# Hybrid encoder block on eight cores: ten experts' weights rewritten instead of nine, pieces placed further apart and through the merge, pair 1 summed over the whole comparison

## The chip, the cores and the metric

The kernel runs on the 8 cores of one Trainium2 chip. Every core computes one of the 8 sequences of the batch on its own; nothing is exchanged. Each core has TensorE (PE: matmul, with a separate track for loading weights), VectorE (DVE), ScalarE (ACT), GpSimd (POOL) and SyncE (SP), which issues DMAs only. The 16 DMA engines of a core serve all of its queues. The metric is the device time in microseconds of the slowest core.

## The reference

```python
def reference(x, ...):
        h = rms_norm(x, norm1_g[l])
        proj = jnp.einsum('bsd,dc->bsc', h, w_in[l])
        qa, ka, va, qn, kn, vn, ga, gn = jnp.split(proj, SPLIT_POINTS, axis=-1)
        ...   # rotary + QK-norm, dilated sliding-window attention in 3 head groups -> y_a
        y_a = jnp.einsum('bsc,cd->bsd', y_a.reshape(B, S, DIL_OUT), w_dil_branch[l])
        ...   # QK-norm, 2-D neighbourhood attention on the 64 x 64 token grid -> y_b
        y_b = jnp.einsum('bsc,cd->bsd', y_b.reshape(B, S, NA_WIDTH), w_na_branch[l])
        merged = jax.nn.sigmoid(ga) * y_a + jax.nn.sigmoid(gn) * y_b
        x = x + jnp.einsum('bsd,de->bse', merged, w_out[l])
        h2 = rms_norm(x, norm2_g[l])
        x = x + expert_choice_ffn(h2, w_router[l], w_gate[l], w_up[l], w_down[l])

def expert_choice_ffn(h, w_router, w_gate, w_up, w_down):
    aff = jax.nn.softmax(jnp.einsum('bsd,de->bse', h, w_router), axis=-1)
    gates, idx = lax.top_k(aff.transpose(0, 2, 1), cap)      # 16 experts, cap = 512 tokens each
    ...
    a = jnp.einsum('becd,edf->becf', xin, w_gate)
    u = jnp.einsum('becd,edf->becf', xin, w_up)
    y = jnp.einsum('becf,efd->becd', jax.nn.silu(a) * u, w_down)
    ...
```

A sequence has 4096 tokens of width 1024; x and all weights are float32.

## The kernel before, in words

The program is written by hand, engine by engine: each stage has one function per engine (B_pe, B_act, B_pool, ...), each engine runs its functions in order, and semaphores tie them together. Nothing is planned by a scheduler; the order on each queue is the order of the loops.

**Stages.** A and the first segment of the projection (AB_*): the norm of x, its transposes, and values. The projection (B_*): the chunks of w_in (256 columns, loaded in pairs and cast to bf16 by GpSimd's queue, `load_wpair`), with kinds 'd' (dilated q and k: norm and rotary), 'n' (neighbourhood q and k: norm), 'v' and 'g' (gates: sigmoid). The results for q, k and the gates go through a ring `stg` of 7 tiles of [128, 1024] and are stored by SyncE to qkT and sgT in HBM; before a tile is written again, `stg_free` waits for its store. The dilated attention (C_*), the neighbourhood attention (D_*). The merge (E_*): for each of 128 items, 8 blocks of 512 tokens with 16 each, TensorE makes both branch products in psE (lines 1410 and 1412), VectorE multiplies them with the gates (1347, 1348), GpSimd adds them into mT (1310); 20 items later TensorE makes the output product of a tile of 128 tokens in psX (1395), VectorE adds x to it (1337), x1 is stored, normed, transposed and routed (1320 to 1448), one tile for every four items. SyncE loads x for it (1299, two buffers xt2), stores x1 and h2 (1294, 1290). The routing (F_*) finds for experts 0 and 1 the 512th largest affinity by 7 rounds of a 16-way search. The experts (G_*): 16 experts in order, each with gate and up products (1865), transposes of the gathered tokens of the next (1805), and the down product (1878).

**Weights of the experts.** w_gate, w_up and w_down are float32 in HBM and needed in bf16 in SBUF. A DMA that casts is issued by GpSimd (queue q0). For the experts in the list PRE the weights are rewritten ahead of time: `convert` (lines 235 and 237) copies one piece of 128 rows of one matrix from HBM to a bf16 scratch tensor wcv in HBM, 24 pieces for an expert, `N_CONV` = 24 x len(PRE). `convert_next(e, n)` issues the next n pieces. For an expert in PRE, `G_load` is issued by SyncE from wcv (line 1740), after a wait for all N_CONV pieces; for one that isn't, it is issued by GpSimd in float32 (line 1742).

**Where pieces are issued**, all by GpSimd: in B_pool, where every item adds PACE of its kind to `due` and a piece is issued each time it reaches 4.4, behind a wait for that item's product; in C_pool, one for every second window of 48 (from the third); in D_pool, one for every third group of 128 (from the fourth), and then all that are left. E_pool issues none.

**The search of the experts.** Pair p (experts 2p and 2p + 1) is searched in 7 rounds. VectorE compares the affinities of both experts with 15 middles (`S_count_dve`), TensorE sums over partitions (`S_total_pe`), VectorE picks the next interval (`S_pass_dve`). Pairs 0 and 1 compare in two halves, each with its own count of f_half, and TensorE sums each half in four products of 120 columns (line 1603). Later pairs compare in one (line 1551), reduce on VectorE, and TensorE sums 30 columns (1606), waiting on f_cnt. Pair 1 is searched beside the products of expert 0.

## Time and profile before

| | us |
|---|---|
| median of 3 runs (lowest to highest) | 2145.64 (2143.09 to 2147.2) |
| the profiled execution's own time | 2146.5 |
| its span on the slowest core (core 2) | 2144.8 |
| spans of cores 0 to 7 | 2116.2, 2141.2, 2144.8, 2129.5, 2120.8, 2142.9, 2141.6, 2127.4 |

| busy, core 2 | us | share |
|---|---|---|
| PE | 1946.8 | 91% |
| DVE | 1123.6 | 52% |
| ACT | 1034.2 | 48% |
| POOL | 594.6 | 28% |

The profile is one execution, shown for its slowest core unless another is named. Its 40 slices are 53.6 us each. DMA share is the mean busy share of the 16 DMA engines of the core; packets of several queues can be in flight on one engine at once, so that it can exceed 1. Granted clock is that of TensorE, 1.00 being 2.4 GHz and 0.50 being 1.2 GHz. q0 is GpSimd's queue (pieces, casting loads, gathers, scatters), q1 is SyncE's, q10 ScalarE's.

### The profile page before, as it was taken

The page shows a single profiled execution, that of the slowest core. Times are in us where ns is not written, and L with a number is a line of the kernel's source. Part 1 is how long each engine was busy: PE and PEld are TensorE (multiplying, and loading weights), DVE is VectorE, ACT ScalarE, POOL GpSimd, SP SyncE. Part 2 cuts the span into 40 slices and gives each one's busy share as a digit, 9 for nine tenths or more (in the row PEclk, how much of TensorE's full clock was granted, in tenths as well). Part 3 has the DMA queues.
Part 4 walks back from the last instruction along what each step waited for, and adds up shares of the span by engine and source line. Part 5 has one row for each costly group of instructions (what it writes and reads, how often), then busy time and mean ns, then how long its engine had stood idle before and what let it go on. Part 6 is the DMA issues. An engine that isn't in the chain of part 4 may idle for free.

```text
span 2144.8 us, 42926 instructions; the slowest of 8 cores (2116.2 to 2144.8 us)
## 1 busy us (share of the span) xinstructions
PE 1946.8 (91%) x14242; PEld 1063.8 (50%) x14242; DVE 1123.6 (52%) x1995; ACT 1034.2 (48%) x1691; POOL 594.6 (28%) x680
## 2 busy tenths in 40 slices
PE   5999998999989998877789998289999999999997
PEld 4964443448434445544356665144444444444443
DVE  3659895452000057788677775656565544646111
ACT  5557777782323357789736656122222222222231
POOL 4336663111111110112153331104323333233221
PEclk9999999999999978889899999599999999999999
DMA  9749999999898798879976754727999999999994
GB/s 246 209 69 139 131 140 144 131 149 157 176 150 162 141 184 196 187 121 193 135 188 244 249 205 172 254 105 167 192 198 232 177 235 192 202 218 184 235 163 82
DMA packets 124837, 378.12 MB, mean 176 GB/s; under 512 B 14544, under 2 KB 41296, under 8 KB 107984
## 3 DMA queue, kind: packets, MB, share of 16 engines
q0 software_dynamic: 58688, 170.69, 53.9%
q1 hardware_dynamic: 65072, 192.11, 30.8%
q10 hardware_dynamic: 864, 12.58, 1.5%
q8 instruction: 121, 1.98, 0.4%
q14 instruction: 92, 0.75, 0.1%
HBM read 395.00 MB, written 157.29 MB: 258 GB/s over the span
## 4 chain that ended last, share of the span: by engine, by line
PE 76%; DVE 7%; issue 5%; ACT 5%; DMA 4%; POOL 2%; DVEq 0%; ACTq 0%; another core or an unknown queue 0%; POOLq 0%; SPq 0%
PE ps_psG L1865 20%; PE ps_psA L512 17%; PE ps_psG L1878 10%; PE ps_psA L508 6%; PE ps_psX L1395 5%; PE ps_psE L1412 2%; PE ps_sps L892 2%; PE ps_yd L923 2%; ACT sb_ptn L1189 2%; DMA sgT<-sb_stg 2%; DMA qkT<-sb_stg 1%; PE ps_tpF L1383 1%; DMA sb_wbf<-w_in 1%; POOL sb_t L720 1%; PE ps_psE L1410 1%
## 5 line engine op out<-in xcount | busy, mean ns | idle before, releaser
L512 PE MATMUL ps_psA<-sb_hT,sb_wbf 128*128 128x512 bf16 x2304 | 527.1, 381 | 18.4 <-DVE sb_stg L680 11.4
L1865 PE MATMUL ps_psG<-sb_xinT,sb_wgu 128*128 128x512 bf16 x2048 | 450.9, 380 | 1.0 <-DVE sb_xinT L1933 1.0
L512 PEld LDWEIGHTS ps_psA<-sb_hT,sb_wbf 128*128 128x128 bf16 x2304 | 225.4, 98 | 282.6 <-issue 24.7
L1865 PEld LDWEIGHTS ps_psG<-sb_xinT,sb_wgu 128*128 128x128 bf16 x2048 | 196.4, 98 | 233.7 <-issue 3.1
L1903 ACT ACTIVATE sb_sa<-ps_psG 128x512 f32<-128x512 f32 x128 | 76.4, 597 | 339.6 <-PE ps_psG L1865 339.6
L1878 PE MATMUL ps_psG<-sb_wdn,sb_actT 128*128 128x512 bf16 x1024 | 225.1, 380 | 1.3 <-DVE sb_actT L1957 1.2
L1957 DVE TENSOR_TENSOR sb_actT<-sb_sa,ps_psG 128x512 bf16<-128x512 f32 x128 | 86.9, 687 | 243.2 <-PE ps_psG L1865 241.5
L1769 POOL DMA_INDIRECT out<-sb_yst,sb_idx_all x64 | 103.5, 1618 | 254.4 <-ACT sb_yst L1922 186.6
L1005 DVE TENSOR_TENSOR sb_pt<-sb_pt,sb_cstb 128x768 bf16<-128x768 bf16 (+2 forms) x64 | 38.4, 606 | 255.4 <-ACT sb_pt L951 255.0
L1878 PEld LDWEIGHTS ps_psG<-sb_wdn,sb_actT 128*128 128x128 bf16 x1024 | 98.7, 98 | 117.9 <-issue 3.0
L1922 ACT ACTIVATE sb_yst<-ps_psG,sb_gate_all 128x512 f32<-128x512 f32 x128 | 87.9, 687 | 141.6 <-PE ps_psG L1878 141.6
L1759 POOL DMA_INDIRECT sb_xg<-h,sb_idx_all x64 | 93.8, 1466 | 219.3 <-DVE sb_idx_all L1707 189.6
L508 PE MATMUL ps_psA<-sb_wbf,sb_hT 128*128 128x256 bf16 x1280 | 146.8, 275 | 8.0 <-DMA sb_wbf<-w_in 5.3
L623 ACT ACTIVATE sb_stg<-ps_psA 128x512 bf16<-128x512 f32 x128 | 75.9, 597 | 152.1 <-PE ps_psA L512 137.1
L508 PEld LDWEIGHTS ps_psA<-sb_wbf,sb_hT 128*128 128x128 bf16 x1280 | 130.4, 111 | 18.6 <-issue 9.2
L720 POOL TENSOR_TENSOR sb_t<-sb_qnb,sb_cosT 128x512 f32<-128x512 bf16 x96 | 111.7, 1163 | 76.1 <-DVE sb_stg L694 70.2
L1310 POOL TENSOR_TENSOR sb_mT<-sb_m,sb_m 128x256 bf16<-128x256 f32 x128 | 92.0, 728 | 141.4 <-DVE sb_m L1348 141.1
L641 ACT ACTIVATE sb_rstd<-sb_lnb 128x512 f32<-128x512 f32 x160 | 100.8, 630 | 33.7 <-DVE sb_stg L680 10.0
L1395 PE MATMUL ps_psX<-sb_WO,sb_mT 128*128 128x512 bf16 x512 | 115.7, 379 | 0.0
L629 ACT ACTIVATE sb_sqb<-ps_psA 128x512 bf16<-128x512 f32 x160 | 95.5, 597 | 41.4 <-PE ps_psA L512 35.4
L951 ACT ACTIVATE sb_pt<-ps_sps 128x1024 bf16<-128x1024 f32 (+2 forms) x96 | 88.5, 928 | 41.5 <-PE ps_sps L892 26.8
L1436 ACT CAST sb_h2b<-sb_h2f 128x1024 bf16<-128x1024 f32 x32 | 66.2, 2069 | 80.6 <-DVE sb_h2f L1325 80.6
(153 smaller groups left out, 2992.0 us busy)
## 6 DMA issues: line engine op xcount, KB each, us to landing
sb_wgu<-wcv SPq DMA_DIRECT2D x36, 1024.0 KB, 16.3
sb_xt<-x SPq DMA_DIRECT2D x64, 512.0 KB, 6.8
qkT<-sb_stg SPq DMA_DIRECT2D x80, 256.0 KB, 13.0
wcv<-w_gate POOLq DMA_DIRECT2D x72, 256.0 KB, 11.5
wcv<-w_up POOLq DMA_DIRECT2D x72, 256.0 KB, 9.0
wcv<-w_down POOLq DMA_DIRECT2D x72, 256.0 KB, 9.3
sb_wdn<-wcv SPq DMA_DIRECT2D x18, 1024.0 KB, 19.1
sgT<-sb_stg SPq DMA_DIRECT2D x64, 256.0 KB, 5.7
```

The source lines that it names most:

```text
L508: ins = e.matmul(ps[:, 0:CW], lhsT=tok(hT[:, c, :]), rhs=wb_[:, c, :], start=(c == 0), stop=(c == 7))
L512: ins = e.matmul(ps[:], lhsT=wb_[:, c, j * 128:(j + 1) * 128], rhs=hT[:, c, tb * 512:(tb + 1) * 512], start=(c == 0), stop=(c == 7))
L629: e.activation(out=sqb[q % 3][:], in_=ps[:], func=AF.Square).then_inc(b_sq, 1)
L641: e.activation(out=rstd[q % 2][:], in_=lnb[q % 2][:], func=AF.Exp, scale=-0.5).then_inc(b_rstd, 1)
L720: e.tensor_tensor(out=t1[d % 2][:], in0=qnb[d % 3][:], in1=cosT[:, tb * 512:(tb + 1) * 512], op=ALU.mult).then_inc(b_t1, 1)
L951: e.activation(out=pt[i % 4][:, :, f:t], in_=sps[i % 2][:, :, f:t], func=AF.Exp, scale=0.125).then_inc(c_exp, 1)
L1310: e.tensor_tensor(out=mT[tb % 2][:, ob, hf * 256:(hf + 1) * 256], in0=m1[q % 2][:], in1=m2[q % 2][:], op=ALU.add).then_inc(e_mT, 1)
L1395: ins = e.matmul(psX[ch][:], lhsT=mT[tb % 2][:, c, a * 128:(a + 1) * 128], rhs=WO[:, c, ch * 512:(ch + 1) * 512], start=(c == 0), stop=(c ...
L1759: e.indirect_dma_start(out=xg[s_][:], out_offset=None, in_=h2_d, in_offset=bass.IndirectOffsetOnAxis(ap=idx_all[:, x, sc:sc + 1], axis=0)) ...
L1769: e.indirect_dma_start(out=out_d, out_offset=bass.IndirectOffsetOnAxis(ap=idx_all[:, x, sc:sc + 1], axis=0), in_=yst[sc][:], in_offset=Non ...
L1865: ins = e.matmul(psG[i % 5][:], lhsT=wgu[2 * k_ + q % 2][:, c, f * 128:(f + 1) * 128], rhs=xT[:, c, :], start=(c == 0), stop=(c == 7))
L1878: ins = e.matmul(psG[i % 5][:], lhsT=aT[:, fc, sc * 128:(sc + 1) * 128], rhs=wdn[k_][:, fc, ch * 512:(ch + 1) * 512], start=(fc == 0), sto ...
```

## The change

An expert (3) is added to PRE, so there are ten of 24 pieces: 240. In B_pool a piece is due at 5.0 instead of 4.4. The call that issues all that is left moves from the end of D_pool to the end of E_pool, and E_pool issues one piece after the addition of every third item from the sixth. For pair 1 the comparison is one instruction over both experts, counted on f_cnt, and TensorE sums it in four products of 240 columns; pair 0 is left as it was. The index of f_cnt for later pairs moves by one pair.

```diff
@@ -113,7 +113,7 @@
 GV_COL = {'qa': 0, 'ka': 1, 'qn': 2, 'kn': 3}
 CW = 256
 
-PRE = [0, 1, 2, 4, 6, 8, 10, 12, 14]
+PRE = [0, 1, 2, 3, 4, 6, 8, 10, 12, 14]
 
 K = 1024
 
@@ -720,8 +720,8 @@
                         e.tensor_tensor(out=t1[d % 2][:], in0=qnb[d % 3][:], in1=cosT[:, tb * 512:(tb + 1) * 512],
                                         op=ALU.mult).then_inc(b_t1, 1)
                     due += PACE[kd]
-                    if due >= 4.4:
-                        due -= 4.4
+                    if due >= 5.0:
+                        due -= 5.0
                         e.wait_ge(b_mm, n + 1)
                         convert_next(e, 1)
 
@@ -1123,7 +1123,6 @@
                     e.wait_ge(d_mul, 64)
                     for c in range(8):
                         e.dma_start(out=WO[:, c, :], in_=wo_d[c * 128:(c + 1) * 128, :]).then_inc(wo_ld, 16)
-            convert_next(e, N_CONV)
 
         def D_pv(e, n, part, blk, fresh, first, last):
 
@@ -1309,6 +1308,9 @@
                         e.wait_ge(e_px, 8 * (tb - 1))
                     e.tensor_tensor(out=mT[tb % 2][:, ob, hf * 256:(hf + 1) * 256], in0=m1[q % 2][:], in1=m2[q % 2][:],
                                     op=ALU.add).then_inc(e_mT, 1)
+                    if q >= 4 and q % 3 == 0:
+                        convert_next(e, 1)
+            convert_next(e, N_CONV)
 
         def E_dve(e):
             e.wait_ge(g2_ld, 16)
@@ -1544,9 +1546,12 @@
         def S_count_dve(e, p, r):
 
             if p <= 1:
-                for h in range(2):
+                for h in range(2 if p == 0 else 0):
                     e.tensor_tensor(out=cmpb[:, h], in0=affT[:, 2 * p + h, None, :].to_broadcast([128, N_MID, NT]),
                                     in1=mid[:, h, :, None].to_broadcast([128, N_MID, NT]), op=ALU.is_ge).then_inc(f_half, 1)
+                if p == 1:
+                    e.tensor_tensor(out=cmpb[:], in0=affT[:, 2:4, None, :].to_broadcast([128, 2, N_MID, NT]),
+                                    in1=mid[:, :, :, None].to_broadcast([128, 2, N_MID, NT]), op=ALU.is_ge).then_inc(f_cnt, 1)
             else:
                 step(e, e.tensor_tensor(out=cmpb[:], in0=affT[:, 2 * p:2 * p + 2, None, :].to_broadcast([128, 2, N_MID, NT]),
                                         in1=mid[:, :, :, None].to_broadcast([128, 2, N_MID, NT]), op=ALU.is_ge))
@@ -1591,14 +1596,18 @@
 
         def S_total_pe(e, p, r):
 
-            if p > 1:
-                e.wait_ge(f_cnt, N_ROUND * (p - 2) + r + 1)
+            if p >= 1:
+                e.wait_ge(f_cnt, N_ROUND * (p - 1) + r + 1)
             if r == 0 and p:
                 e.wait_ge(g_cs, 2 * p)
                 e.wait_ge(f_sl, p)
-            if p <= 1:
+            if p == 1:
+                for q in range(4):
+                    ins = e.matmul(tot8, lhsT=ones_b, rhs=cmpb[:].rearrange("p e k (q i) -> p (e k) q i", q=4)[:, :, q, :],
+                                   start=(q == 0), stop=(q == 3))
+            elif p == 0:
                 for h in range(2):
-                    e.wait_ge(f_half, 2 * (N_ROUND * p + r) + h + 1)
+                    e.wait_ge(f_half, 2 * r + h + 1)
                     for q in range(4):
                         ins = e.matmul(tot8[:, 8 * N_MID * h:8 * N_MID * (h + 1)], lhsT=ones_b,
                                        rhs=cmpb[:, h].rearrange("p k (q i) -> p k q i", q=4)[:, :, q, :], start=(q == 0), stop=(q == 3))
```

## Rows read from the trace of the kernel before

**Rows 1.** The page: core 2's span, and TensorE's busy tenths in 40 slices.
```profile
span 2144.8 us, 42926 instructions; the slowest of 8 cores (2116.2 to 2144.8 us)
...
PE   5999998999989998877789998289999999999997
```

**Rows 2.** The view of the cores: span and granted clock.
```profile
core 1: 2141.2 us, clock 0.953
...
core 5: 2142.9 us, clock 0.955
```

**Rows 3.** L512 of cores 0 and 2, L1412: ns, first and last start us.
```profile
L512 PE MATMUL ps_psA<-sb_hT,sb_wbf x2253: 377/379/631, 127.0 to 744.5; 128*128 128x512 bf16 x188
...
L512 PE MATMUL ps_psA<-sb_hT,sb_wbf x2304: 376/379/632, 127.4 to 763.1; 128*128 128x512 bf16 x192
...
L1412 PE MATMUL ps_psE<-sb_attnT,sb_PB x512: 271/273/273, 1075.9 to 1304.0; 128*128 128x256 bf16 x171
```

**Rows 4.** Windows, TensorE, core 1 then 2: busy us (records), clock, DMA share, GB/s.
```profile
340.00:400.00 60.00, 51.49 (x232) 0.94 1.09 151
580.00:625.00 45.00, 41.12 (x177) 0.92 0.88 149
...
340.00:400.00 60.00, 48.62 (x219) 0.91 1.04 145
580.00:625.00 45.00, 37.97 (x167) 0.92 0.93 153
```

**Rows 5.** Core 2: waits (total, times, longest) and chain (start, us).
```profile
DVE sb_stg L680 <- DMA qkT<-sb_stg: 16.3, 2, 13.7
ACT sb_stg L623 <- DMA sgT<-sb_stg: 15.0, 2, 8.2
...
346.65 31.06 DMA qkT<-sb_stg
...
578.63 33.23 DMA sgT<-sb_stg
```

**Rows 6.** Queue q0 (packets, MB, share) of 855:872, 200:300; window of the merge.
```profile
q0 software_dynamic: 64, 0.52, 23.7%
...
q0 software_dynamic: 3744, 7.28, 65.0%
...
1120.00:1300.00 180.00, 180.00 (x1522) 121.19 (x1521) 134.15 (x277) 107.53 (x162) 66.46 (x93) 1.00 0.65 228
```

**Rows 7.** Merge timeline (start, us), and landing of an x load from 1243.2:1251.
```profile
1200.27 0.74 SPq L1299 DMA_DIRECT2D sb_xt<-x  x1
...
1213.40 1.51 DVE L1337 TENSOR_TENSOR sb_x<-ps_psX,sb_xt 128x512 f32<-128x512 f32 x2
...
sb_xt<-x SPq DMA_DIRECT2D x1, 512.0 KB, 11.9
```

**Rows 8.** GpSimd in the merge (page), both lines' durations; loads after it.
```profile
L1310 POOL TENSOR_TENSOR sb_mT<-sb_m,sb_m 128x256 bf16<-128x256 f32 x128 | 92.0, 728 | 141.4 <-DVE sb_m L1348 141.1
...
L1310 POOL TENSOR_TENSOR sb_mT<-sb_m,sb_m x128: 719/727/740, 1078.2 to 1307.3; 128x256 bf16<-128x256 f32 x128
...
L235 POOL DMA_DIRECT2D wcv<-w_gate x72: 486/491/568, 137.0 to 1024.2; - x72
...
1344.95 2.94 SPq L1740 DMA_DIRECT2D sb_wgu<-wcv  x4
```

**Rows 9.** Neighbourhood stage: a stall (timeline) and its window.
```profile
1032.72 0.49 PE L1166 MATMUL ps_spn<-sb_q2b,sb_k2b 64*128 64x372 bf16 x2 [6.34 <-issue]
...
1000.00:1090.00 90.00, 65.78 (x916) 38.74 (x916) 67.34 (x132) 58.97 (x93) 21.84 (x40) 0.89 1.02 150
```

**Rows 10.** Timeline: comparison of pair 1; line of later pairs.
```profile
1404.86 1.23 DVE L1548 TENSOR_TENSOR sb_cmpb<-sb_affT,sb_mid 128x480 bf16<-128x480 f32 x2 [0.17 <-DVE sb_mid L1542]
...
L1551 DVE TENSOR_TENSOR sb_cmpb<-sb_affT,sb_mid x42: 1147/1158/1159, 1457.5 to 1950.0; 128x960 bf16<-128x960 f32 x42
```

**Rows 11.** Expert stage timeline: the only long wait for a gather.
```profile
1847.34 1.05 PE L1805 MATMUL ps_tpG<-sb_cstb,sb_xg 128*128 128x128 bf16 x16 [2.64 <-DMA sb_xg<-h,sb_idx_all]
```

## The prediction

> **What bounds the kernel now.** I read the views in this order: the page, the cores, the lines that mark the stages, the windows where TensorE falls short, the waits and the chain there, then the DMA queues. The page shows a TensorE that is busy nearly everywhere: of 40 slices of 53.6 us most are 9, with an 8 at the 7th and the 12th, 7s in the neighbourhood stage and a 2 at routing [rows 1]. So what a core loses is a list of short holes, and the question is which of them the DMA engines make. The stage marks of core 2 are: projection 127.4 to 763.1 us (line 512), merge from 1075.9 to about 1344 us (line 1412 and the first load behind it) [rows 3, 8]. Core 0 does the same projection in 617.5 us instead of 635.7 [rows 3]. That difference of 18.2 us is what is to be explained, since the slowest core is the time, and cores 1 and 5 stand only 3.6 and 1.9 us behind core 2 [rows 1, 2].
>
> The windows give it. In 340:400 core 2's TensorE is busy 48.62 of 60 us and in 580:625 37.97 of 45: 11.4 + 7.0 = 18.4 us idle. The granted clock is 0.91 and 0.92 there, which is worth at most 60 x 0.09 + 45 x 0.08 = 9.0 us more (part of it falls on idle time). The DMA share stands at 1.04 and 0.93. Core 1 has the same two holes, 8.5 + 3.9 = 12.4 us and at most 7.2 us of clock [rows 4]. The waits name the cause: VectorE waited 13.7 us for a store of qkT and ScalarE 8.2 us for one of sgT; the chain has these two stores at 31.06 and 33.23 us each [rows 5]. They are stores from the ring of seven staging tiles, late because SyncE's queue shares the DMA engines with the pieces of expert weights that GpSimd issues. So in these places the projection is bound by DMA, elsewhere by TensorE.
>
> **Fewer pieces beside the projection (PACE).** The items after the first segment sum to 96 x 2.3 + 64 x 2.1 + 64 x 0.9 + 128 x 1.8 = 643.2 of due time. At 4.4 that is 146 pieces, at 5.0 it is 128: 18 fewer, 12% fewer at any place. What one piece (0.262 MB written) costs the 16 engines: in 855:872, nearly alone, q0 took 23.7% of 17 us for 0.52 MB, so 2.0 us; in 200:300 it took 65.0 us for 7.28 MB, so 2.34 us [rows 6]. Before the first hole the load runs from about 297 us, so 64 us with 64/4.2 = 15.2 pieces, then 13.5. That is 1.7 x 2.34 = 4.1 us of engine time returned. SyncE's stores live from what q0 leaves, about half of the engines, so the late store comes some 8 us earlier: 31 becomes 23. The hole of 11.4 us shrinks to about 3. Before the second hole (556 to 612 us) 13.3 pieces become 11.8, 1.5 x 2.2 = 3.3 us, 6 to 7 us of landing: the hole of 7.0 nearly closes. The low clock comes after these holes, so most of its 9.0 us goes too, but the part in idle time is not won twice. I take 18 of the 27.4 us for core 2 and in the same ratio (two thirds) 13 of 19.6 us for core 1. Bounds: 0, if weight loads alone make the holes, and 27 and 20 us if they close. **Sum: core 2 at 2127, core 1 at 2128, core 5 as core 2, so some -16.5 us on the slowest.**
>
> **Attention stages.** The 23 and 42 pieces there are issued as before. Only their numbers shift. Removed are the 5 that were issued in a block after the last of them. They ended beside the first merge items, where the psX products have not begun; I count 0, bounds -2 and 0.
>
> **41 pieces in the merge, 6 behind it.** q = 6, 9, ..., 126 is 41 pieces; 128 + 23 + 42 + 41 = 234 of 240, so 6 are left for the end (the "about 44" is 41 or 47 by how one counts). GpSimd's issue: 0.49 us each, after the addition of the same item; GpSimd is busy 92.0 and idle 141.4 us over the 128 additions, 1.1 us per item [rows 8]. What is queued behind an issue is the next addition, and for that VectorE waits with its third product and TensorE with psE. 0.49 fits in 1.1: 0 us; if it did not, 41 x 0.49 = 20 us. DMA: line 1412 takes 228.1 us for 128 items [rows 3], 1.8 us each; the first 20 have no output products beside them and are quicker, the others I put at 1.95, so one piece per 5.9 us. That adds 2.0/5.9 = 0.34 to 2.34/5.9 = 0.40 to a DMA share of 0.65 [rows 6]: 0.99 to 1.05. The merge becomes a stage with full DMA engines. What depends on it: the load of x for tile t + 2 is issued at 1200.27 and read at 1213.40, so it has 13.1 us, and lands in 11.9 us in a gate load's shadow now [rows 7]. There it will be late by 0 to 3 us, six times; VectorE then stands, and with it psE after its two banks. TensorE is 180.00 of 180 us busy in this window [rows 6], so nothing is there to absorb it but the buffers. I take +3 us, bounds 0 and the rival below.
>
> The last 6 pieces are issued after the addition at 1307.3 us; 6 x 2.34 = 14 us plus a landing gives about 1327 us. SyncE's wait for all pieces stands ahead of its first weight load at 1344.95 us [rows 8]: 18 us of cover, cost 0. If the cover is gone, the load of expert 0's weights moves, which is hidden under routing until that too is used up.
>
> A row of the neighbourhood stage speaks against this move. TensorE stood 6.34 us with no one to wait for ("issue") at 1032.72 us, in a window of DMA share 1.02 and 916 products in 90 us [rows 9]. The Trainium skill, Runtime: NRT & Kernel Launch, Instruction fetch mechanics, says that the sequencer streams its program in 16 KiB blocks by a DMA queue of its own, and that crossing a block is "mostly hidden". By that rule such holes would not be there at all, the merge would have none either, and the sum would stay; by the row a full DMA stage costs 6 us at a time, and four such holes would make it +24. The row and the rule differ here, the row decides for that stage. For the merge I take 0, because its product rate (1522 in 180 us, 8.5 per us) is below that stage's (10.2 per us) [rows 6, 9], and keep the 24 us as part of the slower case.
>
> **Expert 3 in bf16.** Its six loads go from GpSimd's queue (casting) to SyncE's. SyncE passes them in order between experts 2 and 4, on waits that are met in that order. In the expert stage TensorE waits for DMA once at length, 2.64 us for a gather [rows 11]; a queue with one casting expert less may end that. -1 us on the slowest core, bounds -2.6 and 0.
>
> **Pair 1 in one comparison.** Two halves take 1.23 us together, the whole (as later pairs do) 1.158 us [rows 10]. TensorE sums 4 x 240 columns instead of 8 x 120, the same columns. Where it waits for the comparison (rounds 0 and 1) it can no longer start with the first half: at most 0.4 us twice, less 7 x 0.07 won. 0 us, bounds -0.5 and +0.8.
>
> **How the numbers follow.** -16.5 + 3 - 1 = -14.5 us on a span of 2144.8 gives 2130.3 us. The profiled run was 2146.5, so 1.7 us lie around the span: 2132.0. The median 2145.64 is 0.9 below that run: 2131.1, so 2131.
>
> **Rivals.** (a) The holes of the projection stay, since each begins with a weight load of 1 MB cast on the same queue and not with the pieces. For it: such a load asks for the work of four pieces at once, ahead of the next pieces. Against: core 0 has the same loads and yet a projection 18.2 us shorter [rows 3], so the depth of the holes hangs on a small margin, and 18 pieces are more than that. It gives 2145 + 3 - 1 = 2147, within 0.2%. Chance 0.16.
> (b) The merge becomes bound by DMA. Place: x loads and gate loads of the merge; VectorE waits for x, TensorE for VectorE. Price: at 2.34 us per piece the engines are asked for 1.05 of their time, and where full queues also make SyncE's own transfers dearer by a tenth (0.65 to 0.71), 1.11; over 41 x 5.9 = 241 us that is 27 us. With it 2131 - 3 + 27 = 2155. It decides for slower from 1.09 on (21 us): 14.5 won and 4.3 needed beyond, plus my 3. The holes of rows 9 have the same sign and size (24 us). Against it: q0 alone had 65% of the engines in 200:300, and TensorE's slices there are 9s [rows 1, 6]; and the x loads have 13.1 us. Chance 0.20.
> (c) Both holes close, the clock with them, and the merge hides all: -22 on the slowest core, 2124 and down to 2119. Chance 0.16.
> (d) The change doesn't do what it says: the due rule doesn't thin the pieces since GpSimd is late anyway. In the waits of GpSimd its pieces wait for TensorE's products, not for the queue, so no: 0.02, at (a)'s time.
> My forecast, 2126 to 2139: 0.46.
>
> A difference under 0.2%, 4.3 us, is about what a measurement of this kernel cannot tell from none. Faster: 0.46 + 0.16 and a little of (a) = 0.63; within: 0.17; slower: 0.20. The range reaches from (c) to (b): 2117 to 2155.
>
> **What would show it.** Right: TensorE busy over 56 of 60 us in the window of the first hole and full in the second; qkT's longest wait under 5 us; line 512 ending below 750 us on all cores; merge from first 1412 to the loads at 268 to 272 us, with a DMA share near 1.0, x loads landing under 14 us; six pieces in a block near 1290 us and the first weight load at its old distance. Wrong: the same two holes (a); a merge of 285 us or more, with VectorE's line 1337 waiting for x or TensorE's issue holes in it (b).

## The result and the profile after

The kernel after takes 2175.61 us (median of 4 runs, 2174.46 to 2178.91), the kernel before 2145.35 us beside it: a ratio of 1.0163, 95% interval 1.0139 to 1.0187. It is slower by 30 us. I had predicted 2131, with a range of 2117 to 2155. Some executions fall into a second state, in which the cores of one die show a lower granted clock and take some per cent longer; medians and ratios in this document are of executions outside it, and the projection given for nine at 4.7 is that of the cores whose clock had not fallen.

The page of the kernel after, to be read against [rows 1]: span, TensorE's busy tenths, and the lines of the chain that ended last. In slices 22 to 24 (1141 to 1304 us) the three 9s of before are 8, 7 and 8, and a load of x, which was not among the lines of the chain before, is 6% of it.

```profile
span 2172.9 us, 42706 instructions; the slowest of 8 cores (2151.8 to 2172.9 us)
...
PE   5999999999999988777788788469999999999997
...
PE ps_psG L1874 20%; PE ps_psA L512 13%; PE ps_psG L1887 10%; PE ps_psA L508 6%; DMA sb_xt<-x 6%; POOL sb_t L720 4%; PE ps_psX L1397 3%; DVE sb_stg L694 3%; ACT sb_ptn L1188 2%; PE ps_sps L892 2%; PE ps_yd L923 2%; PE ps_psE L1414 1%; DMA sb_wbf<-w_in 1%; DVE sb_ydsum L996 1%; PE ps_tpG L1814 1%
```

Cut at the first product of each stage (lines 512, 892, 1166, 1412), at the last copy of the routing logits, at the first gate product of the experts and at the end of the last down product, the two profiled executions compare so:

| us | before, 8 cores | after, 8 cores | before, core 2 | after, core 6 (slowest) | difference |
|---|---|---|---|---|---|
| projection | 617.8 to 636.0 | 611.2 to 613.6 | 636.0 | 611.5 | -24.5 |
| dilated attention | 154.8 to 158.1 | 157.2 to 165.0 | 155.7 | 162.7 | +7.0 |
| neighbourhood attention | 146.6 to 160.8 | 152.4 to 157.5 | 156.8 | 156.8 | 0 |
| merge | 267.7 to 269.9 | 300.7 to 318.8 | 268.0 | 318.8 | +50.8 |
| routing | 54.6 to 55.4 | 54.6 to 55.3 | 54.9 | 54.9 | 0 |
| experts | 729.8 to 734.7 | 729.4 to 735.3 | 734.3 | 729.6 | -4.7 |

The sum is +28.6, the spans differ by 28.1. The projection won more than I had counted, the merge lost it and more.

**Projection.** Line 512 and the windows of the two holes on core 2, after (to be read against [rows 3, 4, 5]); the last line is its only wait for a store of qkT. A window's row gives the busy us (records) of TensorE, of its weight loads, of VectorE, ScalarE and GpSimd, then the granted clock, the DMA share and GB/s:

```profile
L512 PE MATMUL ps_psA<-sb_hT,sb_wbf x2304: 376/379/379, 125.7 to 738.1; 128*128 128x512 bf16 x192
```

```profile
340.00:400.00 60.00, 59.28 (x276) 26.81 (x275) 25.91 (x36) 51.95 (x92) 9.37 (x17) 1.00 1.02 151
580.00:625.00 45.00, 45.00 (x210) 20.34 (x208) 0.00 (x0) 15.63 (x27) 5.37 (x10) 1.00 0.98 173
```

```profile
DVE sb_stg L680 <- DMA qkT<-sb_stg: 3.0, 1, 3.0
```

Both holes are closed (0.7 us idle of 105, where it was 18.4) and the clock with them is 1.00. The DMA share is about as high as before (1.02 and 0.98 against 1.04 and 0.93), so the share alone doesn't tell whether a store comes late.

**Merge.** Core 6: the window 1120 to 1320 us, its queues, and the median landing of its transfers:

```profile
1120.00:1320.00 200.00, 168.19 (x1328) 111.74 (x1347) 119.57 (x247) 94.32 (x142) 72.07 (x110) 0.93 0.88 220
```

```profile
q1 hardware_dynamic: 8847, 26.91, 40.8%
q0 software_dynamic: 1797, 7.34, 26.9%
q10 hardware_dynamic: 656, 9.44, 19.5%
...
sb_sg<-sgT ACTq DMA_DIRECT2D x4, 2048.0 KB, 18.5
```

and what its engines waited for in the whole merge, with the loads of x in the chain (start, us):

```profile
DVE sb_x L1339 <- DMA sb_xt<-x: 49.8, 8, 9.3
...
PE ps_psE L1412 <- DVE sb_m L1350: 38.6, 21, 7.9
ACT sb_h2b L1438 <- DMA h<-sb_h2b: 28.5, 5, 9.3
...
PE ps_psX L1397 <- issue: 0.8, 4, 0.2
```

```profile
1110.76 17.54 DMA sb_xt<-x
...
1148.60 20.42 DMA sb_xt<-x
...
1188.73 18.07 DMA sb_xt<-x
...
1225.56 20.93 DMA sb_xt<-x
...
1266.38 20.21 DMA sb_xt<-x
```

The first of these loads in the chain, at 1082.75 us, took 17.04 us, so six loads took 17.0 to 20.9 us. They are the exceptions: the median x load issued in the window lands in 7.6 us (6.1 in the same window of the kernel before, core 2).

One of them in the timeline: the gate load, a piece and the x load leave within 1.2 us, and VectorE, which wants x, stands 9.31 us.

```profile
1147.41 0.33 ACTq L1093 DMA_DIRECT2D sb_sg<-sgT  x1
1147.63 0.52 POOL L235 DMA_DIRECT2D wcv<-w_up  x1
...
1148.60 1.71 SPq L1298 DMA_DIRECT2D sb_xt<-x  x1
...
1169.39 1.29 DVE L1339 TENSOR_TENSOR sb_x<-ps_psX,sb_xt 128x512 f32<-128x512 f32 x2 [9.31 <-DMA sb_xt<-x]
```

That is once per block of 16 items, some 40 us apart. VectorE waits 49.8 us for x; TensorE, behind it, waits 38.6 us for VectorE, and 4.5 us on the same core of the kernel before. The rest of the merge's growth is the clock. Core 6, the whole merge, before and after, and 5 us behind the stall shown above:

```profile
1072.40:1340.10 267.70, 251.89 (x2081) 167.48 (x2110) 186.43 (x385) 150.28 (x227) 91.94 (x128) 1.00 0.62 211
...
1058.60:1377.40 318.80, 265.42 (x2081) 173.19 (x2110) 186.30 (x387) 149.97 (x227) 114.66 (x175) 0.94 0.86 214
```

```profile
1170.00:1175.00 5.00, 3.34 (x16) 2.46 (x18) 3.24 (x10) 2.53 (x6) 2.62 (x4) 0.54 0.81 285
```

The merge grew by 51.1 us on this core: TensorE was idle for 37.6 us more (15.8 before, 53.4 after), and the same 2081 records took 13.5 us more. In the 5 us behind the stall the granted clock is 0.54, so TensorE ran most of them at the lower level, 1.2 GHz, after it had stood still; from 1175 to 1200 us it is back at 1.00. Over the eight cores the merge grew by 40.4 us on average, 27.9 of them idle and 12.5 slower products. So a late x load costs its wait and, behind that, some us of TensorE's clock; the prediction counted this for the projection's holes but had no term for it in the merge.

It is the place and the mechanism of rival (b). A piece costs 26.9% of 200 us / 27 pieces issued = 2.0 us of 16 engines, at the low end of my two figures. What I hadn't counted in the forecast is that the gate loads get dearer beside them: 19.5% of 200 us for 9.44 MB is 4.1 us per MB; in the same window of the kernel before it was 13.4% for 10.49 MB, 2.6 us per MB.

### The profile page after: what moved, and what is told of

It is laid out like the page before. It is cut to its first block, busy times and chain, and to the rows that moved or that the text cites. A ratio compares the mean times of both kernels' runs of the same rounds, so it can differ in the third digit from the quotient of the medians.

```text
span 2172.9 us, 42706 instructions; the slowest of 8 cores (2151.8 to 2172.9 us)
## 1 busy us (share of the span) xinstructions
PE 1948.3 (90%) x14058; PEld 1071.0 (49%) x14214; DVE 1122.6 (52%) x1988; ACT 1034.5 (48%) x1691; POOL 605.4 (28%) x698
## 3 DMA queue, kind: packets, MB, share of 16 engines
q10 hardware_dynamic: 864, 12.58, 2.3%
## 4 chain that ended last, share of the span: by engine, by line
PE 65%; DVE 9%; DMA 8%; issue 6%; ACT 5%; POOL 5%; DVEq 0%; SPq 0%; POOLq 0%; ACTq 0%
PE ps_psG L1874 20%; PE ps_psA L512 13%; PE ps_psG L1887 10%; PE ps_psA L508 6%; DMA sb_xt<-x 6%; POOL sb_t L720 4%; PE ps_psX L1397 3%; DVE sb_stg L694 3%; ACT sb_ptn L1188 2%; PE ps_sps L892 2%; PE ps_yd L923 2%; PE ps_psE L1414 1%; DMA sb_wbf<-w_in 1%; DVE sb_ydsum L996 1%; PE ps_tpG L1814 1%
## 5 line engine op out<-in xcount | busy, mean ns | idle before, releaser
L512 PE MATMUL ps_psA<-sb_hT,sb_wbf 128*128 128x512 bf16 x2253 | 520.0, 379 | 3.0 <-DVE sb_stg L680 0.4
L512 PEld LDWEIGHTS ps_psA<-sb_hT,sb_wbf 128*128 128x128 bf16 x2304 | 225.1, 98 | 261.6 <-issue 0.8
L1887 PE MATMUL ps_psG<-sb_wdn,sb_actT 128*128 128x512 bf16 x992 | 220.1, 379 | 3.1 <-DVE sb_actT L1966 1.4
```

Source lines behind the costliest of these rows:

```text
L512: ins = e.matmul(ps[:], lhsT=wb_[:, c, j * 128:(j + 1) * 128], rhs=hT[:, c, tb * 512:(tb + 1) * 512], start=(c == 0), stop=(c == 7))
L1887: ins = e.matmul(psG[i % 5][:], lhsT=aT[:, fc, sc * 128:(sc + 1) * 128], rhs=wdn[k_][:, fc, ch * 512:(ch + 1) * 512], start=(fc == 0), sto ...
```

## The experiments

All lengths are those of the stages as cut above, over the 8 cores of one profiled execution; the merge repeats far better than whole times (267.7 to 269.9 us over all cores of before, small pieces, pair 1 alone and nine at 4.7) and carries the argument. "Before beside it" is the median of the kernel before in the same series; the ratio is not the quotient of the two medians. Small gate loads has one such run, so no ratio.

| run | experts | pieces in merge | merge, us | median | before beside it | ratio (95%) |
|---|---|---|---|---|---|---|
| after | 10 | 41 + 6 | 300.7 to 318.8 | 2175.61 | 2145.35 | 1.0163 (1.0139 to 1.0187) |
| small pieces | 8 | 41 of 16 rows | 268.5 to 269.9 | 2136.42 | 2145.58 | 0.9965 (0.9926 to 1.0004) |
| x in four buffers | 10 | 41 + 6 | 293.4 to 309.6 | 2172.61 | 2145.58 | 1.0093 (1.0043 to 1.0143) |
| nine in gaps | 9 | 23 | 270.9 to 274.6 | 2137.53 | 2145.58 | 0.9930 (0.9888 to 0.9972) |
| pair 1 alone | 9 | 0 | 268.5 to 269.6 | 2136.80 | 2145.58 | 0.9938 (0.9884 to 0.9991) |
| ten in gaps | 10 | 40 + 7 | 299.0 to 315.3 | 2170.24 | 2151.04 | 1.0103 (0.9988 to 1.0217) |
| nine in shadow | 9 | 23 | 268.4 to 287.1 | 2142.78 | 2151.04 | 0.9968 (0.9917 to 1.0020) |
| nine at 4.7 | 9 | 15 | 267.9 to 269.0 | 2135.59 | 2151.04 | 0.9971 (0.9915 to 1.0027) |
| pace alone | 9 | 23 in a block ahead | 300.1 to 311.7 | 2167.77 | 2151.04 | 1.0104 (0.9990 to 1.0219) |
| nine, four buffers | 9 | 23 | 267.8 to 270.1 | 2133.59 | 2137.56 | 0.9954 (0.9917 to 0.9990) |
| small gate loads | 10 | 41 + 6 | 277.5 to 281.5 | 2141.23 (one run) | 2137.56 | |
| none in dilated | 8 | 22 | 269.5 to 274.1 | 2148.51 | 2137.56 | 1.0022 (0.9987 to 1.0056) |
| thirty in gaps | 9 | 30 | 278.8 to 284.9 | 2143.92 | 2137.56 | 1.0018 (0.9981 to 1.0056) |

My theory after the result: the merge asks the DMA engines for more than they give, so x and the stores of h2 come late. Its rivals: GpSimd's issues delay the additions; the lead of the x load is too short; it is the coincidence of a piece with a gate load and an x load, whatever the volume.

**Small pieces.** The 41 issues stay in their places, but copy 16 rows in place of 128 (to a scratch tensor of their own; eight experts rewritten).

```diff
-PRE = [0, 1, 2, 3, 4, 6, 8, 10, 12, 14]
+PRE = [0, 1, 2, 4, 6, 8, 10, 12]
...
-                        convert_next(e, 1)
+                        k = q // 3 - 2
+                        e.dma_start(out=small_d[k], in_=wd_d[3, k * 16:k * 16 + 16, :]).then_inc(cv_st, 16)
```

> Edit: eight experts are rewritten (3 and 14 left out), so that the projection, the dilated and the neighbourhood stage issue all 192 pieces at the new pace; in the merge GpSimd issues 41 DMAs at the same places as the change, but of 16 rows instead of 128, into a scratch tensor that nothing reads (an eighth of the bytes). Traffic theory (the merge is slow because a full piece beside a gate load makes the x loads late): merge 268 to 272 us as before, against 301 to 319 in the change. Issue theory (GpSimd's 0.49 us per DMA, or its descriptors, hold up the additions): merge stays at 290 us or more. Both: projection 611 to 614 us on every core as in the change, against 618 to 636 before. Sum if the traffic theory holds: slowest core about 2125 us, plus what the experts cost with eight of them read by casting loads, 0 to 25 us.

The merge is 268.5 to 269.9 us, that of the kernel before. 41 issues on GpSimd cost nothing; the 0 of my prediction for them holds. (The expert stage took up to 763.6 us on core 3, so the whole is no measure. None in dilated, with the same eight experts rewritten, has at most 740.2, so this length is not put down to the number of experts.)

**x in four buffers.** The load of x goes out 8 items earlier, into a ring of four.

```diff
-        xt2 = ring_at("xt2", M_X, 2, [128, D], F32)
+        xt2 = ring_at("xt2", M_V1, 4, [128, D], F32)
...
-                t = tile_at(u, 16)
+                t = tile_at(u, 8)
-                    if t >= 2:
-                        e.wait_ge(e_x1, 2 * t - 2)
+                    if t >= 4:
+                        e.wait_ge(e_x1, 2 * t - 6)
```

> Edit: the changed kernel with four buffers for x in the merge instead of two, each load issued eight items earlier, so that a load has 28 us instead of 13 before it is read; the pieces are all as in the change. Traffic theory in the form that the two x buffers are the limit: the 18 to 21 us landings are covered, merge 270 to 280 us, whole kernel 2125 to 2140 us. Bandwidth theory (the 16 DMA engines are simply full, any buffer only moves the wait): merge stays above 295 us, with VectorE or ScalarE waiting for the stores of x1 and h2 instead, whole kernel 2165 us or more.

VectorE's wait for x is gone (one of 1.4 us is left, on core 6) and the merge is only 7 to 9 us shorter. Core 2's waits for DMA in the merge show where it went, to the stores:

```profile
ACT sb_h2b L1438 <- DMA h<-sb_h2b: 76.2, 13, 11.0
DVE sb_x L1339 <- DMA out<-sb_x: 18.3, 6, 4.1
```

A lateness that moves to the next transfer in line is a sign of volume, not of a lead too short.

**Nine in gaps.** Nine experts, so 23 pieces in the merge, placed in the second half of each block, after the gate load has landed.

```diff
-PRE = [0, 1, 2, 3, 4, 6, 8, 10, 12, 14]
+PRE = [0, 1, 2, 4, 6, 8, 10, 12, 14]
...
-                    if q >= 4 and q % 3 == 0:
+                    if q % 16 in (8, 11, 14):
```

> Edit: the changed kernel with nine experts rewritten as before (expert 3 left out), so that 23 pieces are left for the merge instead of 47, three in each block of 16 items, at the items 8, 11 and 14, behind the gate load that is issued at item 2 of each block. Coincidence theory (a piece costs only where it meets the 2 MB gate load): x loads land in under 13 us, merge 268 to 272 us, whole kernel 2120 to 2130 us. Bandwidth theory (each piece costs its share of the merge wherever it stands): half of the 33 to 51 us that the change lost, merge 284 to 292 us, whole kernel about 2145 us.

The merge is 270.9 to 274.6 us, between my two cases and near the first. The ratio says 0.7% faster than before. Pair 1 alone, in the same series, has 0.9938 with no stage that gained, so a difference of this size is not clear of the noise. Core 6, the same window and its queues:

```profile
1120.00:1320.00 200.00, 194.07 (x1621) 127.06 (x1620) 140.05 (x283) 120.06 (x182) 72.79 (x107) 1.00 0.87 243
```

```profile
q1 hardware_dynamic: 11631, 35.32, 54.2%
q0 software_dynamic: 1440, 4.46, 17.1%
q10 hardware_dynamic: 587, 8.41, 14.5%
```

The DMA share, 0.87, is that of the kernel after (0.88), with TensorE busy 194 of 200 us instead of 168. The same share stands over a merge that loses 3 us on this core and over one that loses 51: once transfers are late, the stage stretches and the share no longer tells how much is asked for.

**Pair 1 alone**, on the kernel before: the edits of the two functions of the search.

```diff
+                if p == 1:
+                    e.tensor_tensor(out=cmpb[:], in0=affT[:, 2:4, None, :].to_broadcast([128, 2, N_MID, NT]),
+                                    in1=mid[:, :, :, None].to_broadcast([128, 2, N_MID, NT]), op=ALU.is_ge).then_inc(f_cnt, 1)
```

> Edit: the kernel before with the comparison and the sums of pair 1 changed alone. My theory: nothing that can be measured, -0.5 to +0.8 us, expert stage 730 to 735 us. Rival (TensorE loses its start on the first half in every round): up to +0.4 us in each of seven rounds, +2.8 us, still below 0.2%.

The expert stage is 729.4 to 732.8 us, against 729.8 to 734.7 before. The ratio's interval ends just under 1, but no stage shows a gain that can be given to the edit; I count it as nothing.

**Ten in gaps.** Volume against coincidence, first side: the pieces of the kernel after, none beside a gate load's start.

```diff
-                    if q >= 4 and q % 3 == 0:
+                    if q % 16 in (7, 9, 11, 13, 15):
```

> The kernel after with the same ten experts; 40 pieces in the merge as before, but none beside a gate load: with items 7, 9, 11, 13 and 15 of each 16, and 7 behind the last item. If the merge (300.7 to 318.8 us in the kernel after) is long because a piece meets a gate load and an x load at once, it falls to 275 to 285 us here, x loads land under 14 us, and the kernel is near 2145. If the volume of the pieces fills the DMA engines, the merge keeps 297 us or more (the stall moves to the stores of x1 and h2 in the second half of each block) and the kernel is at 2165 to 2175. I give the volume 0.6.

299.0 to 315.3 us: nothing is won. Core 7 waits 39.5 us for x in 7 waits and 28.5 us for the store of h2 in 7. At this volume the place doesn't matter.

**Nine in shadow.** Second side: 23 pieces, all beside the gate loads.

```diff
-                    if q >= 4 and q % 3 == 0:
+                    if q % 16 in (2, 4, 6):
```

> Nine experts, 23 pieces in the merge as in the run with nine experts, but inside the shadow of the gate loads: with items 2, 4 and 6 of each 16 in place of 8, 11 and 14. Same volume, other place. If coincidence is what counts, the merge grows from 270.9 to 274.6 us to 285 to 295, with x loads landing at 16 to 20 us, and the kernel stands at 2150 to 2158. If only volume counts, the merge stays at 271 to 277 us and the kernel at 2139. I give coincidence 0.6.

Four cores stay at 268.4 to 269.7 us, four are at 278.6 to 287.1 (core 2, the longest, waits 24.5 us for x in 9 waits; core 3, at 269.7, 3.2 us in 2). The 285 to 295 I gave was reached on one core only, yet the effect is there in this one profile: place matters near the limit, by up to 18 us on some cores, against at most 7 in the gaps. Why four cores escape it is not known.

**Nine at 4.7.** Fewer pieces for the merge by more in the projection.

```diff
-                    if due >= 5.0:
-                        due -= 5.0
+                    if due >= 4.7:
+                        due -= 4.7
...
-                    if q >= 4 and q % 3 == 0:
+                    if q % 16 in (9, 13):
```

> Nine experts, a piece due at 4.7 in the projection (136 pieces in place of 128), 15 pieces in the merge, with items 9 and 13 of each 16. If the merge's loss is about 4 us for 23 pieces in its gaps, it is 268 to 272 us here; the projection is 611 to 613 us if the step from 4.4 to 5.0 had room to spare, and 615 to 622 with the holes of the kernel before half open if it had not. Whole: 2133 to 2138 in the first case, 2138 to 2144 in the second.

The merge takes 15 pieces for nothing. The projection is 611.3 to 620.6 us on cores 0 to 3, 6 and 7, and core 2 waits 9.7 us again for a store of qkT (3.0 in the kernel after): the holes begin to open again between 5.0 and 4.7. So 128 pieces are what the projection carries; the 18 taken out of it were not too many.

**Pace alone**, the most telling one: the kernel before with 5.0 in place of 4.4 and nothing else. The 23 pieces that are left go out in one block at the end of the neighbourhood attention, as its 5 did.

```diff
-                    if due >= 4.4:
-                        due -= 4.4
+                    if due >= 5.0:
+                        due -= 5.0
```

> The kernel before with one edit: a piece due at 5.0 in the projection. Nine experts, the 23 pieces that are left issued in one block at the end of the neighbourhood attention, none in the merge. If the prediction's first step holds by itself, all projections take 611 to 613 us and the slowest core gains 16 us less what the attention stages give back: 4 to 6 us if the dilated attention is slower whenever all cores enter it together (157 to 164 us), none if that comes from something else in the other runs. The block is 23 x 2.0 = 46 us of all engines at the start of the merge: 0 if it ends ahead of the first x loads, 5 to 15 us if not. Whole: 2132 to 2137 if it is covered, 2140 to 2150 if not.

The projection is 611.0 to 612.1 us on every core, and the merge 300.1 to 311.7, nearly as bad as with 47 pieces spread, and 32 to 43 us longer than before where I expected 5 to 15 at worst. Core 7, window 1050 to 1140 us, its queues, the landings, and two of its waits for x:

```profile
1050.00:1140.00 90.00, 57.18 (x430) 35.81 (x427) 43.27 (x100) 20.03 (x32) 36.83 (x59) 0.83 1.00 158
```

```profile
q0 software_dynamic: 2270, 7.39, 72.7%
q1 hardware_dynamic: 1395, 4.58, 17.7%
...
sb_xt<-x SPq DMA_DIRECT2D x6, 512.0 KB, 29.1
wcv<-w_gate POOLq DMA_DIRECT2D x8, 256.0 KB, 26.0
wcv<-w_up POOLq DMA_DIRECT2D x8, 256.0 KB, 49.4
wcv<-w_down POOLq DMA_DIRECT2D x8, 256.0 KB, 72.8
```

```profile
1098.68 1.29 DVE L1337 TENSOR_TENSOR sb_x<-ps_psX,sb_xt 128x512 f32<-128x512 f32 x2 [9.88 <-DMA sb_xt<-x]
...
1121.91 1.29 DVE L1337 TENSOR_TENSOR sb_x<-ps_psX,sb_xt 128x512 f32<-128x512 f32 x2 [16.07 <-DMA sb_xt<-x]
```

While a pile stands on GpSimd's queue, that queue takes 72.7% of the engines and all of SyncE's transfers have 17.7%: x lands in 29.1 us, where it took 7.3 on core 7 in the same window of the kernel before. Behind 1165 us no core waits for x at all. The block is not absorbed by the items without output products; those are over at 1079 us, the pile at about 1140 (q0's share falls from 68.2% in 1130:1140 to 9.9% in 1140:1160). So with nine experts the 23 pieces that the slower pace leaves over cost 32 to 43 us as a block and 3 to 7 in the merge's gaps. Nine experts with the pieces at every third item, as the kernel after has them, were not run, so how much of its loss the tenth expert alone makes is argued from the volume and not shown.

**Nine, four buffers**: the two edits together.

> The run with nine experts and 23 pieces in the second half of each block, with four buffers for x in place of two and each load issued 8 items earlier. In that run the merge was 270.9 to 274.6 us with two small waits: x (6.9 us) and the store of h2 (10.4 us). If the engines have room over and only the lead of the x load is short, the merge falls to 268 to 271 us and the kernel to 2136. If earlier x loads push the stores out, as they did with ten experts, nothing is won: 270 to 275 us, 2139. I give the second 0.6.

The merge is 267.8 to 270.1 us, that of the kernel before, with the projection at 611.5 to 613.5. Near the limit the longer lead does help; I had given that 0.4. The ratio is 0.9954 (0.9917 to 0.9990): faster, but by no more than pair 1 alone showed without a cause. This is the version I would keep. By the ratio it can't be told from nine in gaps, whose interval overlaps; by the merge it is 3 to 4 us better.

**Small gate loads.** All 47 pieces, but the gate loads of blocks 2 to 7 bring 0.25 of 2 MB; those blocks multiply with gates of an earlier one.

```diff
+            n = 16 if tb < 2 else 2
-            e.dma_start(out=sg[tb % 2][:],
-                        in_=sgT_d[tb]).then_inc(sg_ld[tb % 2], 16)
+            e.dma_start(out=sg[tb % 2][:, 0:n],
+                        in_=sgT_d[tb][:, 0:n]).then_inc(sg_ld[tb % 2], 16)
```

> The kernel after, all 240 pieces in their places, but the gate loads of blocks 2 to 7 bring an eighth of their 2 MB (the other gates of the block are those of an earlier block). That takes 6 x 1.8 MB from the merge, of which 12.6 MB cost 50 us of the 16 engines in the kernel after. If the merge of the kernel after (300.7 to 318.8 us) is long because the engines are asked for more than they have, it falls by 30 us or more, to 268 to 280 us, and the kernel to 2135 to 2145. If the pieces themselves stop something other than the engines (an order on GpSimd's queue, a wait for a piece), it stays above 295 us. I give the volume 0.85.

277.5 to 281.5 us, 23 to 37 us less (30 on the eight cores' average), by taking bytes off another queue and touching no piece. By itself this edit also shortens the load that a piece and an x load meet. But ten in gaps took the pieces away from that meeting at the same volume and won nothing, so the two together show volume as the cause. Whether the limit is the 16 engines or the memory behind them no run separates: a piece reads 512 KB and writes 256 KB in HBM. Core 4's window and queues:

```profile
1120.00:1320.00 200.00, 190.15 (x1570) 126.21 (x1592) 137.56 (x280) 114.97 (x173) 83.39 (x129) 0.99 0.94 218
```

```profile
q1 hardware_dynamic: 10758, 32.69, 55.5%
q0 software_dynamic: 2803, 9.38, 34.5%
q10 hardware_dynamic: 621, 1.11, 3.7%
```

**None in dilated.** Is the longer dilated attention due to its pieces? Eight experts, none issued there, 22 in the merge's gaps.

```diff
             for w in range(3, NWIN, 2):
                 e.wait_ge(c_win, w)
-                convert_next(e, 1)
```

> Eight experts rewritten, 128 pieces in the projection, none in the dilated attention, 42 in the neighbourhood attention, 22 in the merge's gaps. It asks whether the dilated attention's 157 to 164 us (154.8 to 158.1 in the kernel before) comes from its 23 pieces. If so it is 150 to 155 us on all cores here; if it comes from all eight cores entering it together, with the pieces having no part, it stays at 157 to 164. Merge 270 to 274 us. The whole hangs on expert stages with eight casting experts, 730 to 764 us each, so it isn't a measure: 2130 to 2150.

161.4 to 165.2 us on all cores: no, the pieces are not the cause. They are gone, the DMA share of the stage is 0.60 where it was 0.81 in the kernel after, and it is not shorter. Core 0's waits of line 892 there:

```profile
PEld ps_sps L892 <- issue: 10.6, 8, 3.7
PE ps_sps L892 <- issue: 6.4, 2, 3.3
```

In the kernel before, core 2 has 5.6 and 1.9 us of them; in the kernel after, core 6 has 11.6 and 6.9. TensorE stands there with nothing to wait for that the profile shows. Over all its lines and the eight cores these waits of TensorE average 2.9 us in the dilated attention before (1.0 to 5.4) and 6.9 after (3.9 to 8.4). The stage grew by 5.4 us on average, 2.1 of them busy time at a slightly lower clock (0.81 to 0.80) and the rest idle time, which these waits more than fill.

**Thirty in gaps.** 5.3 in the projection (121 pieces), 30 in the merge.

```diff
-                    if due >= 5.0:
-                        due -= 5.0
+                    if due >= 5.3:
+                        due -= 5.3
...
-                    if q >= 4 and q % 3 == 0:
+                    if q % 16 in (8, 10, 12, 14):
```

> Nine experts, a piece due at 5.3 in the projection (121 pieces), so 30 in the merge, with items 8, 10, 12 and 14 of each 16. It fills the row of loads: 0 pieces 268, 15 pieces 268, 23 pieces 271 to 275, 47 pieces 301 to 319 us. If the engines' spare time is a threshold (0.35 x 268 = 94 us against 2.06 us a piece and 24 us that the other transfers grow by), 30 pieces are 62 + 15 us and still fit: 273 to 279 us. If each piece past 15 costs its engine time on the path, 30 pieces cost 15 x 2.1 = 31 us more than none: 295 us or over. The projection is 611 to 613 us, no shorter than at 5.0. Whole: 2140 to 2146 in the first case.

278.8 to 284.9 us, above the first case and far under the second. The row of loads is then: 0 and 15 pieces 268 to 270 us, 23 pieces 271 to 275, 30 pieces 279 to 285, 47 pieces 301 to 319. It bends at about 20 pieces, and behind that each piece costs from the middle of 23 (273) to the middle of 30 (282) 1.3 us, from there to 47 (310) 1.6 us.

## Why the prediction was wrong

The step that failed is "I take +3 us" in the paragraph on 41 pieces in the merge. It was 31 to 51 us, core by core.

- **The demand was well estimated, its meaning was not.** I had 0.99 to 1.05 of the engines. By the rows of after: 0.65 x 268 = 174 us of other transfers, 47 x 2.0 = 94 us of pieces, and 12.58 MB x 1.5 us = 19 us by which the gate loads grew: 287 us, 1.07 of 268. I called that "a stage with full DMA engines" and then gave it 3 us, as if everything up to 1.0 were free and only the end of one x load counted. The runs put the limit lower: with 15 pieces (174 + 30 = 204 us, 0.76) nothing is lost. With 23 it is 174 + 46 and 11 for the gates (14.5% of 200 us for 8.41 MB, 3.4 us per MB), so 231 us or 0.86, and 3 to 7 us are lost; with 30 it is 11 to 17. Small gate loads fit in: 174 + 94 less 11.0 MB x 2.6 = 29 us is 239 us, 0.89, and 9 to 13 us are lost. These demands are estimates, added up from shares of other windows.
- **Each late transfer was priced as one tile's delay.** I counted an x load late by 0 to 3 us, six times. On core 6 it landed six times in 17.0 to 20.9 us instead of 11.9, and VectorE waited up to 9.3; behind such waits TensorE's products also ran for a while at the lower clock, 13.5 us in all. Once the engines are behind, the delay doesn't stay with the one load in the gate load's shadow: ten in gaps and four buffers show it moving to the next transfer in line.
- **Rival (b) had it**, place and mechanism, with 27 us at a demand of 1.11 and a chance of 0.20. It was too low by half for the slowest core, since it took the engines as usable to 1.0. At the 0.88 that the window shows, 287 us of demand take 326 us; at 1.0 they take 287. The slowest core's 318.8 and the eight cores' mean of 309 lie between. What I held against it ("q0 alone had 65% of the engines in 200:300, and TensorE's slices there are 9s") is a stage where hardly any transfer is on TensorE's path. "TensorE is 180.00 of 180 us busy", which stands under the +3 us, should have raised that term: where no slack is left, any lateness ends on the path.
- **Six pieces behind**: right, routing and the experts' first products kept their distance (54.6 to 55.3 us). **GpSimd's issues** 0: right (small pieces). **The instruction holes of [rows 9]** as a part of the slower case: they did not come; TensorE's longest wait for issue at its output products in the merge of after is 0.2 us. The Trainium skill, Runtime: NRT & Kernel Launch, Instruction fetch mechanics, calls the crossing of a program block "mostly hidden". The merge agrees (0.2 us). In the dilated attention the waits for issue more than doubled (2.9 to 6.9 us on average), but no run shows whether they are such crossings.
- **Fewer pieces in the projection**: the mechanism was right, the size too small. Core 2 went from 636.0 to 612.7 us (-23.3, I took 18 of at most 27.4), core 1 by 17.1 (I took 13 of 19.6), core 5 by 21.5. All cores now take 611.2 to 613.6, so the holes closed entirely, as in rival (c). Pace alone confirms it with that one edit.
- **Attention stages** 0: missed. The dilated attention is 157.2 to 165.0 us, 5.4 us more than before on average and 9.6 on core 0. The pieces aren't it (none in dilated). In the kernel before the cores leave the projection between 744.5 and 763.1 us, after within 3 us of each other, and the nearest reading is that they then disturb each other. But pace alone has cores at 156.0 and 156.8 us under the same condition, and thirty in gaps has all eight at 155.8 to 160.6 with starts within 4.2 us of each other. I couldn't set the cores apart in one program, so this was not tried and stays open. The growth is TensorE's waits for issue, by their size; what makes them longer is not shown.
- **"The 5 that were issued in a block", counted at 0.** True of 5. The sentence hid that with the slower pace the block would be 23, and pace alone shows what it costs: 32 to 43 us. I had reasoned on where the call moved, not on what it would have to carry.
- **Expert 3, -1 us**: nothing; the stage is 729.4 to 735.3 us, it was 729.8 to 734.7. The tenth expert doesn't pay. Whether the ninth does is not shown: with eight, cores need up to 763.6 us in small pieces but at most 740.2 in none in dilated, and runs with nine or ten reach 743.9 (x in four buffers). **Pair 1** 0: right.

Without the merge my sum would have been close to the measured one by luck: -23 for the projection and +7 for the dilated attention are two misses that nearly cancel against my -16.5 and 0. The prediction failed by the one stage to which new work was given.

## What to carry to other kernels

A DMA share summed to 1.0 isn't a stage with room to the brim. In this merge, whose transfers have a due time and little lead (two buffers), time was lost from an estimated demand of about 0.85 on, and past it each piece cost most of its own engine time (1.3 to 1.6 of 2.0 us). A stall of TensorE was paid twice, by the wait and by the lower clock behind it. Background copies should be metered by what each stage has left, and never be issued as a pile ahead of a stage with short loads on its path, since here the pile's queue took most of the engines until it was through. Before adding a background copy, ask what it buys: here the tenth expert bought nothing and put 24 more pieces into the merge, which could take about 20.

## What I had not expected of the hardware

- A queue with a pile of casting copies held 72.7% of the engines against 17.7% for SyncE's queue, which had transfers pending too. The Trainium skill, DMA: Bandwidth & Descriptors, Queues, rings and completion order, says that each engine takes the queues in turn, a packet at a time. In the window of pace alone q0's packets took 0.727 x 1440 / 2270 = 0.46 us each and SyncE's 0.177 x 1440 / 1395 = 0.18 us (1440 being 16 engines times 90 us). Packets that took longer explain a part of the difference; q0 also had 1.6 times as many, which turns by one packet each would not give if both queues always had one waiting. The trace doesn't show at which moments SyncE's had none, nor whether what the profile counts as a packet (3.3 KB in both queues) is what an engine takes in one turn.
- TensorE's clock fell behind a single short stall: in the kernel after, core 6's TensorE stood still for 7.86 us up to 1171.48 us, its granted clock was 0.54 in 1170:1175, and 1.00 again in 1175:1200.
- Gate loads of 2 MB took 4.1 us of the engines per MB beside 41 pieces and 2.6 us without, while SyncE's transfers hardly changed (40.8% of 200 us for 26.91 MB is 3.0 us per MB, before 50.1% for 34.11 MB, 2.9). For such loads a sum of shares from a calm stage was too low; the reason is not shown.
